# Four changes of order in a diffusion backbone: modulation slots, gate rows, level differences on GpSimd, norm waits

### Which function is being tuned?

```python
def _layer(x, ctx, c_act, cctx_act, p, cos, sin, last):
    sh1, sc1, g1, sh2, sc2, g2 = split(c_act @ p['w_mod'] + p['b_mod'], 6)   # same for the context
    h = rmsnorm(x, p['norm1']) * (1 + sc1) + sh1
    y, yc = _token_mixers(h, hc, p, cos, sin, last)       # A: window, B: neighbourhood, C: gated linear attention
    x = x + g1 * y
    h2 = rmsnorm(x, p['norm2']) * (1 + sc2) + sh2
    return x + g2 * _peer(h2, p)                          # product-key experts, 128 rows of u and v per token

def _gla_scan(q, k, v, la, s0):                           # branch C, forward and backward
    b = cumsum(la)
    decay = where(causal, exp(b[i] - b[j]), 0)
    att = einsum('id,jd,ijd->ij', q, k, decay)
    o = att @ v + (q * exp(b)) @ s
    s = exp(b[-1]) * s + (k * exp(b[-1] - b)).T @ v
```

### Which lines change?

1. The slot of a w_mod block is free after its product, no longer after its turn; and in the gla runs the turn of a block is put before the product of the next one.
2. In pick the gate rows come after the second feature group, not before the first; in layer 0, ScalarE issues the small loads of layer 1 after the sixth group, not at the start.
3. The four differences of each level are computed by GpSimd, and each signals on its own.
4. In norm1 of layer 1 the second root is taken right after the first tile, not before the last; at the end of the first expert run ScalarE runs a square root on one column, which needs its table.

```diff
+        waiting = None
         for level in range(-1, TAIL + 1):
             order += [(plain[-1], j) for j, at_level in enumerate(R_LEVEL[run]) if at_level == level]
-            order += [(n, j) for n, at_level in zip(mods, MOD_LEVEL[run]) if at_level == level for j in (0, 1)]
+            for n, at_level in zip(mods, MOD_LEVEL[run]):
+                if at_level == level:
+                    order += ([(waiting, 1)] if waiting is not None else []) + [(n, 0)]
+                    waiting = n
+        order += [(waiting, 1)] if waiting is not None else []
...
-        u["free_after"] = max(u["at"].values()) + 1
+        u["free_after"] = (u["at"][0] if u["name"] == "w_mod" else max(u["at"].values())) + 1
...
+                    pool.wait_ge(S["gla_ready"], at("gla_ready", 1))
+                    nq, v = q_tiles(l), nc.gpsimd
+                    for lv in range(LEVELS):
+                        if lv == 1:
+                            pool.wait_ge(S["gla_kT"], at("gla_kT", 6))
+                        if lv >= 2:
+                            pool.wait_ge(S["gla_att"], at("gla_att", lv))
+                        hf = 1 << lv
+                        eq, ek = g["E"][lv % 2]
...
+                        v.tensor_tensor(q5[:, :, :, 1, :], inc[0][:, :, :, 1, :], mid[0], ALU.subtract)\
+                            .then_inc(S["gla_level"], 1)
+                        v.tensor_tensor(k5[:, :, :, 0, :], mid[0], inc[0][:, :, :, 0, :], ALU.subtract)\
+                            .then_inc(S["gla_level"], 1)
+                        v.tensor_tensor(q5[:, :, :, 0, :], mid[1], exc[1][:, :, :, 0, :], ALU.subtract)\
+                            .then_inc(S["gla_level"], 1)
+                        v.tensor_tensor(k5[:, :, :, 1, :], exc[1][:, :, :, 1, :], mid[1], ALU.subtract)\
+                            .then_inc(S["gla_level"], 1)
...
-                        here = [n for n, level in zip(mods, MOD_LEVEL[kind, l]) if level == lv]
-                        for n in here[:-1]:
-                            mod_product(n)
-                            mod_turn(n)
-                        for n in here[-1:]:
-                            mod_product(n)
+                        for m, level in enumerate(MOD_LEVEL[kind, l]):
+                            if level == lv:
+                                if m >= 1:
+                                    mod_turn(mods[m - 1])
+                                mod_product(mods[m])
...
-                        for n in here[-1:]:
-                            mod_turn(n)
...
-                    gate_rows(a["gdiag"], at)
-
...
+                        if gr == 1:
+                            gate_rows(a["gdiag"], at)
                         if gr >= 1:
                             score(gr - 1)
...
-                        act.wait_ge(S["gla_diff"], at("gla_diff", 3 + lv))
+                        act.wait_ge(S["gla_level"], at("gla_level", 4 * lv + 4))
...
-                    if l + 1 < DEPTH:
-                        small_loads(l + 1)
                     gate_diag(a["gdiag"], 5)
...
+                        if gr == 5 and l + 1 < DEPTH:
+                            small_loads(l + 1)
...
+                    if l + 1 < DEPTH:
+                        root_table()
...
-                        if len(batches) == 2 and i == batches[1][0]:
-                            roots(1)
...
                     normalise(0)
+                    if len(batches) == 2:
+                        roots(1)
...
-                        v.tensor_tensor(q5[:, :, :, 1, :], inc[0][:, :, :, 1, :], mid[0], ALU.subtract)
-                        v.tensor_tensor(k5[:, :, :, 0, :], mid[0], inc[0][:, :, :, 0, :], ALU.subtract)
-                        v.tensor_tensor(q5[:, :, :, 0, :], mid[1], exc[1][:, :, :, 0, :], ALU.subtract)
-                        last = v.tensor_tensor(k5[:, :, :, 1, :], exc[1][:, :, :, 1, :], mid[1], ALU.subtract)
-                        last.then_inc(S["gla_diff"], 1)
-
-                    diff(0)
...
                     for lv in range(LEVELS):
-                        if lv + 1 < LEVELS:
-                            if lv == 0:
-                                dve.wait_ge(S["gla_kT"], at("gla_kT", 6))
-                            else:
-                                dve.wait_ge(S["gla_att"], at("gla_att", lv + 1))
-                            diff(lv + 1)
                         if lv >= 1:
                             factors(lv)
                         keep(lv)
```

More of the change, by code:

```diff
@@ L245, in signals @@
         return dict(gla_z=4, gla_abs=4, gla_soft=4, gla_zfree=4, gla_ready=1,
-                    gla_diff=2 + LEVELS, gla_exp=4 + LEVELS, gla_fac=4 + LEVELS, gla_sg=nq,
+                    gla_diff=2, gla_level=4 * LEVELS, gla_exp=4 + LEVELS, gla_fac=4 + LEVELS, gla_sg=nq,
                     gla_kT=6, gla_kcopied=6, gla_upd=6, gla_state=6,
@@ L584, in _, with halves @@
                     pool.dma_start(g["w2"], t["wa2"][l][:, hp, :, :]).then_inc(S["arena_in"], 16)
+                    pool.wait_ge(S["gla_ready"], at("gla_ready", 1))
[7 more added lines that the diff above has]
+                        eq, ek = g["E"][lv % 2]
+                        nb, m = P // (2 * hf), 2 * nq
+                        def halves(z):
+                            return z.rearrange("p m (b s e) -> p m b s e", s=2, e=hf)
+                        lists = [g["P"][d][:, 0:m * PADW].rearrange("p (m i) -> p m i", i=PADW) for d in range(2)]
+                        inc = [halves(lists[d][:, :, 1:PADW]) for d in range(2)]
+                        exc = [halves(lists[d][:, :, 0:P]) for d in range(2)]
+                        mid = [exc[d][:, :, :, 1, 0:1].broadcast_to([P, m, nb, hf]) for d in range(2)]
+                        q5 = halves(eq[:, 0:nq, :, :].rearrange("p t h i -> p (t h) i"))
+                        k5 = halves(ek[:, 0:nq, :, :].rearrange("p t h i -> p (t h) i"))
+                        v.tensor_tensor(q5[:, :, :, 1, :], inc[0][:, :, :, 1, :], mid[0], ALU.subtract)\
[6 more added lines that the diff above has]
+                            .then_inc(S["gla_level"], 1)
                 elif kind == "pick":
@@ L931, in _ @@
                         last.then_inc(S["gla_o"], 1)
[L932 to L935, removed]
+                    if mods:
+                        mod_turn(mods[-2])
+                        mod_product(mods[-1])
+                        mod_turn(mods[-1])
                     pe.wait_ge(S["evac_act"], GROUPS[last_group(r)][1] - 2)
@@ L1290, in level_copies @@
                                 nc.scalar.copy(g["r"][:, j, :], b[:, :]).then_inc(S["evac_act"], 1)
-                        for n, at_level in zip(RUN_MODS[r], MOD_LEVEL[kind, l]):
+                        for m, at_level in enumerate(MOD_LEVEL[kind, l]):
                             if at_level == level:
-                                mod_keep(n)
+                                if m >= 1:
+                                    mod_keep_columns(RUN_MODS[r][m - 1])
+                                mod_keep_row(RUN_MODS[r][m], mod_row[:, :])
+                        if level == TAIL and RUN_MODS[r]:
+                            mod_keep_columns(RUN_MODS[r][-1])
                     exps(0)
```

### What does the profiler show before the change?

One profiled execution on the slowest core, in us unless ns is written; L12 is line 12 of the kernel. 1 busy time (PEld: TensorE's weight loads), 2 busy tenths in 40 slices (PEclk: granted clock), 3 DMA queues, 4 the chain that ended last, 5 costly groups with the idle time before them and its releaser, 6 DMA issues. The chain is left out here.

```text
span 3792.0 us, 28408 instructions
## 1 busy us (share of the span) xinstructions
PE 3106.0 (82%) x9458; PEld 1516.4 (40%) x9458; DVE 1951.6 (51%) x4414; ACT 802.5 (21%) x2174; POOL 903.9 (24%) x826
## 2 busy tenths in 40 slices
PE   6989898999898777777777777798989986777776
PEld 3444545444443222222323222444547772232222
DVE  1464534011247676676766765354442156676754
ACT  2344332100211111111111111233332021111111
POOL 0010000000014444444444444110000004444442
PEclk8989998999999999999999999999999998999999
DMA  5112523222229999999999999612533419999998
GB/s 197 35 37 92 181 88 111 79 84 70 70 88 420 422 419 421 409 409 422 412 421 408 421 412 421 245 55 75 200 108 106 144 67 414 422 419 421 414 421 335
DMA packets 226888, 985.57 MB, mean 260 GB/s; under 512 B 18883, under 2 KB 71029, under 8 KB 128437
## 3 DMA queue, kind: packets, MB, share of 16 engines
q0 software_dynamic: 113792, 815.86, 52.3%
q1 hardware_dynamic: 110928, 167.26, 13.1%
q10 hardware_dynamic: 2020, 0.62, 0.1%
HBM read 982.64 MB, written 1.05 MB: 259 GB/s over the span
## 5 line engine op out<-in xcount | busy, mean ns | idle before, releaser
L1030 PE MATMUL banks<-ring,arena 128*128 128x512 f32 x1840 | 867.3, 616 | 286.9 <-ACT arena L1407 286.9
L1030 PE MATMUL banks<-arena 128*128 128x512 f32 x1232 | 582.5, 617 | 221.5 <-ACT arena L1407 221.5
L1923 DVE SCALAR_TENSOR_TENSOR arena<-ring,arena 128x1024 f32<-128x1024 f32 x460 | 559.4, 1225 | 361.8 <-DMA ring<-in_peer_uv,arena 358.6
L552 POOL DMA_INDIRECT arena<-in_peer_uv,arena x308 | 348.9, 1133 | 1449.0 <-POOLq L591 1014.3
L552 POOL DMA_INDIRECT ring<-in_peer_uv,arena x460 | 521.6, 1134 | 615.5 <-PE banks L1030 597.2
L1030 PEld LDWEIGHTS banks<-ring,arena 128*128 128x128 f32 x1840 | 339.4, 193 | 813.5 <-ACT arena L1407 463.3
L1407 ACT ACTIVATE arena<-ident,arena 128x128 f32<-128x128 f32 x768 | 266.2, 393 | 1588.6 <-DVE arena L1930 1588.6
L674 PE MATMUL banks<-hT,ring 128*128 128x512 f32 (+1 forms) x1536 | 529.5, 499 | 2.8 <-ACTq L1417 2.8
L1923 DVE SCALAR_TENSOR_TENSOR arena<-arena 128x1024 f32<-128x1024 f32 x308 | 375.5, 1225 | 276.6 <-DMA arena<-in_peer_uv,arena 275.2
L1030 PEld LDWEIGHTS banks<-arena 128*128 128x128 f32 x1232 | 227.8, 194 | 572.1 <-ACT arena L1407 308.4
L674 PEld LDWEIGHTS banks<-hT,ring 128*128 128x128 f32 x1536 | 291.8, 192 | 220.6 <-issue 198.8
(11 more groups left out here) (233 smaller groups left out, 2599.2 us busy)
## 6 DMA issues: line engine op xcount, KB each, us to landing
ring<-in_w_mod SPq DMA_DIRECT2D x24, 2048.0 KB, 9.7
ring<-in_w_in SPq DMA_DIRECT2D x34, 1024.0 KB, 5.5
ring<-in_w_in SPq DMA_DIRECT2D x16, 2048.0 KB, 8.1
ring<-in_w_pq SPq DMA_DIRECT2D x8, 2048.0 KB, 8.0
ring<-in_w_oc SPq DMA_DIRECT2D x8, 1024.0 KB, 7.9
ring<-in_w_out SPq DMA_DIRECT2D x4, 2048.0 KB, 7.7
ring<-in_peer_uv,arena POOLq DMA_INDIRECT x460, 13.6
arena<-in_peer_uv,arena POOLq DMA_INDIRECT x308, 13.7
```

Of the source, the lines that this page charges most:

```text
L552: pool.indirect_dma_start(out=slots[k % R], out_offset=None, in_=table, in_offset=bass.IndirectOffsetOnAxis(ap=e["idx"][:, i, k % PK:k % P ...
L1030: last = nc.tensor.matmul(bank[i % 2 + 2 * c][:, :], e["diag"][:, g % DB, :], slots[k % R][:, D + 512 * c:D + 512 * (c + 1)], start=(k % P ...
L1923: v.scalar_tensor_tensor(out=e["junk"][:, g % 2, :], in0=slots[(g - first) % R][:, 0:D], scalar=1.0, in1=e["tok"][:, i, :], op0=ALU.mult, ...
```

### What were the times without the change?

| | |
|---|---|
| time, median of 3 | 3792.51 us (3786.78 to 3794.13) |
| profiled execution, its time and its span | 3793.84 us, 3792.0 us |
| TensorE busy | 3106.0 us (82%) |
| VectorE busy | 1951.6 us (51%) |
| ScalarE busy | 802.5 us (21%) |
| GpSimd busy | 903.9 us (24%) |
| mean granted clock of TensorE | 0.963 |

### What was predicted before the run?

Outside the two expert runs, TensorE was taken to set the time except where idle, so its waits could be saved: 9.5 + 4.5 + 4 + 3 + 10 = 31 us off 3792.5 gave 3761.5 us, range 3747 to 3778 us.

### Faster or slower?

The kernel now needs 0.77% less time.

| | before | after |
|---|---|---|
| time, median of 4 | 3789.65 us (3784.60 to 3794.13) | 3761.57 us (3759.69 to 3763.21) |
| profiled execution, span | 3792.0 us | 3761.4 us |
| VectorE busy | 1951.6 us | 1916.5 us |
| GpSimd busy | 903.9 us | 1024.0 us |
| mean granted clock of TensorE | 0.963 | 0.965 |

The ratio is 0.9923, 95% interval 0.9911 to 0.9935. By the medians the kernel became 28 us faster; by the ratio 29 us, with an interval of 25 to 34 us.

A forecast was written before the change was run, and what follows sets the result against it.

The forecast's parts named there:

- The gate rows: Pick, both layers: TensorE's waits of 8.7 and 2.9 us go, the first score waits 1 us each time; 9.5 us net.
- The small loads: Pick of layer 0: issued later, they help the diagonals of ScalarE be done in time; counted within the 9.5 us.
- The first mod run: Layer 0: the fourth modulation block, awaited 7.7 us, has its load start one product earlier; 4.5 us.
- The levels and the later w_mod waits: Gla runs: differences beside the factors take 10 of 25.0 us of waits; later w_mod waits, some in layer 1, give 4.
- GpSimd's speed: Level differences: assumed twice as long as VectorE's 0.69 us each, 5.5 us a level, spread over two levels by two buffers.
- The slow outcome: Levels: GpSimd takes 2.5 us or more per difference, the loop lengthens, about 3830 us; slower by over 0.2% given 0.06.
- norm1: Layer 1: second root came only with the last tile, ScalarE stood before it; 3 us of 9.9 us of waits.

### Why was the prediction right, and which of its terms were not?

The main cause of the outcome is the new place of the gate rows in the two pick runs: TensorE no longer stands 8.7 and 2.9 us behind ScalarE there. With that edit alone the kernel took 3777.3 us against 3789.8 us, ratio 0.9963 (0.9953 to 0.9974), 14.0 us of the 29 that the ratio of the whole change gives. The four differences on GpSimd are second, 4.9 us when made alone (0.9987, 0.9977 to 0.9997) and 7.2 us together with the modulation slots (0.9981, 0.9969 to 0.9994); the second root of norm1 gives 3.3 us in the traces. The forecast of 3761.5 us stands beside a measured 3761.6 us, and that closeness is luck: it was 31 us taken off a median of 3792.5 us, where the difference measured is 28.1 us off 3789.7 us, and it is a sum of terms that erred in both directions. Sizes below that are said to be of the traces are differences between single profiles, taken against a second profile of the kernel before.

- **The gate rows, forecast 9.5 us, measured 14.0 us.** The step took the waits of 8.7 and 2.9 us and took off 1 us each for the first score behind the gate copies. Those were right: the waits went, and the score waits 0.9 us each time. What it left out is that the idle stretch also made the work behind it slow. In layer 0 the eight gate matmuls took 6.67 us at a granted clock of 0.53 behind 8.65 us of idleness (5.63 us in the second profile of before), and take 3.60 us at 1.00 now; in layer 1 they went from 5.40 to 3.60 us. That is 3.8 to 4.9 us on top of the 9.8 us net of waits, 13.6 to 14.7 us together.
- **The small loads moved behind the sixth group, credited together with the gate rows.** They bring nothing of their own: pick of layer 0 lasts 145.8 us with them at its start and with them later. The diagonals, loads ahead of them included, were done 10.6 us after the start of pick, and the two feature groups keep TensorE busy until 15.5 us.
- **The first mod run, forecast 4.5 us, measured none.** The step took an earlier issue for an earlier arrival, and that failed. The load of the fourth block was issued at 22.2 us and not 28.4 us, and its product began at 39.8 us in both kernels, since the DMA engines were busy all the time from 15 to 40 us, at 361 to 402 GB/s. The DMA share of the kernel before, 1.0 in that stretch, would have told.
- **The levels and the later w_mod waits, forecast 10 + 4 us, measured 8.9 us in the traces of the whole change.** That VectorE's chain set the levels was right: in the second gla of layer 1 the level matmuls came every 4.8 us, and with the differences on GpSimd alone every 3.9 us, and that run lost 3.5 us of 101.9. The w_mod part failed when made alone: with only the earlier slots and later turns the kernel took 3787.0 us against 3789.8 us (0.9996, 0.9986 to 1.0006), which is not to be told from none. In layer 0 the size was wrong. With the differences on GpSimd alone, in the second gla, the wait for the factors fell from 10.6 to 1.1 us, but a w_mod block (4.4 us) and the row copy of ScalarE (3.8 us) were waited for in its place. In the first gla of layer 1 the DMA share is 1.0 through the levels (366 GB/s over 35 us), and it gained 1.1 us.
- **GpSimd's speed, assumed at twice VectorE's 0.69 us.** Each difference of 128x512 took 1.05 to 1.1 us while VectorE did something else and 2.0 us while it ran a factor, 1.32 us in the mean, so the factor of two held; the factor product took 2.1 us where it took 1.22 us before. The slow outcome, a difference of 2.5 us or more, did not come. No run takes the clash away, but the trace of the whole change has it on the path of the last levels of the second gla of layer 0: GpSimd's last four differences, two of them beside factors, took 6.0 us, ScalarE waited 4.8 us for them, and TensorE 3.35 us for the factors behind. With only the differences and the slots changed they took 5.1 us, with one beside a factor, and TensorE waited 1.6 us.
- **norm1, forecast 3 us, measured 3.3 us in the traces.** ScalarE no longer stands between the tiles for the second root. The row that the step took the 3 us from was the wrong one, though: the 9.9 us of waits for VectorE stayed 9.9 us, with the 5.5 us for the first tile in them, and a wait of 2.6 us for ScalarE went. The square root put at the end of the first expert run, which the prediction held to be untouched, changes nothing that shows: it adds a table load of 1.28 us there, and both table loads at the start of the next layer still come. The run takes 14.1 us with it and 14.0 us without.

Pick was given 4.5 us too little, the mod run 4.5 us and the gla runs 5 us too much. The measured terms sum to 14.0 + 8.9 + 3.3 = 26.2 us, 2 to 3 us short of the 28 to 29 us, which is within what single profiles of one kernel differ by.

What stays open: how much the slots add once the differences are on GpSimd. In the traces the four gla runs gained 6.4 us with the differences on GpSimd alone and 12.8 us with both edits, but only 8.9 us in the whole change, which holds the same two edits. The second gla of layer 0 makes up more than that gap, 137.2 against 142.8 us: 3.1 us of it in the levels, where TensorE waits 6.0 against 8.9 us, and 2.5 us behind them, at a granted clock of 1.00 against 0.87. The timed ratios say 1 to 2 us with intervals wider than that (0.9981 for both, 0.9987 and 0.9996 for each alone). Open as well is what made up the rest: 14.0 us, 7.2 us and 3.3 us are 24.5 of the 29 us, and no run isolates the remainder, which is smaller than the intervals.

### What carries over to other kernels?

A wait of TensorE can cost more than its length: look at what runs right behind it, and at which granted clock. Before taking a load issued earlier as one that lands earlier, read the DMA share of that stretch. And when a wait has several candidates close behind each other, taking the longest away shows the next; here, by the traces, two edits had to go together, and a second profile of the unchanged kernel was needed before sizes under 5 us meant anything.

### What did the runs show of the hardware?

GpSimd and VectorE block each other, in turns. The timeline of the changed kernel, second gla of layer 0; first GpSimd (differences of 128x512 elements), then VectorE (two factors of 128x1024, and the two masked copies):

```profile
568.92 1.06 POOL L611 TENSOR_TENSOR arena<-arena 128x512 f32<-128x512 f32 x1
569.94 2.07 POOL L613 TENSOR_TENSOR arena<-arena 128x512 f32<-128x512 f32 x1
571.98 2.04 POOL L615 TENSOR_TENSOR arena<-arena 128x512 f32<-128x512 f32 x1
```

```profile
569.67 1.39 DVE L1786 TENSOR_TENSOR arena<-arena 128x1024 f32<-128x1024 f32 x1 [5.05 <-ACT arena L1308]
570.99 2.11 DVE L1787 TENSOR_TENSOR arena<-arena 128x1024 f32<-128x1024 f32 x1
573.02 1.33 DVE L1818 COPY_PREDICATED arena<-arena,banks 128x512 f32<-128x512 int32 x2
```

Both double while they overlap: 1.06 to 2.07 us, and 1.22 (as before the change) to 2.11 us. The masked copies, which take one operand from PSUM, keep their 1.33 us beside a running difference. The Trainium skill, SBUF — State Buffer, section "SBUF: two separate sides", calls the port pair the two engines share "an exclusive lock, not a bandwidth split", taken by whichever starts first, a GpSimd instruction or a VectorE instruction with two SBUF inputs (the latter only against a GpSimd instruction that reads SBUF, as the differences do), with the other side fully blocked for the instruction. The trace agrees: the factor that started at 570.99 us ended 1.1 us after GpSimd's difference of 569.94 us did, about its own 1.22 us, and the masked copies were left alone. The Trainium skill, GPSIMD Engine Reference, section "3.1 Elementwise", gives a two-input operation about 2.6 cycles an element at 1.2 GHz, from which an estimate is 1.1 us for 512 elements, and the undisturbed 1.05 to 1.1 us agrees.

The granted clock differs between executions of one kernel in the same place: 0.80 and 0.88 in the level stretch of the second gla of layer 0, and, in the first 4 us of the first projection of layer 1, 1.00 and 0.58 in two profiles of the kernel before, 1.00 in the one with only the second root moved, and 0.50 to 0.61 in the five others.
